# Two-layer decoder trunk: the up stage of the expert layers turned from channel-major to token-major

## The chip, the core and the metric

One core of a Trainium2 chip runs the whole kernel in one launch. The metric is device time in microseconds. A run is compared with runs of the kernel before on the same chip; the profile is one execution taken by the hardware profiler.

## What is computed

The model has two layers over 512 tokens of width 1024. Layer 0 is attention, then an expert layer (PEER); layer 1 is a gated MLP with causal spatial mixing (below: the gating stage), then another PEER. The part that matters here is PEER:

```python
def peer_layer(x, norm_g, w_query, sub_keys, expert_down, expert_up):
    hn = rms_norm(x, norm_g)
...
        idx = e1 * PEER_NKEYS + e2                 # 16 of 16384 experts for each token and head
        g = jax.nn.softmax(top, axis=-1)
        hid = jax.nn.gelu(jnp.einsum('td,thkd->thk', xb, expert_down[idx]))
        return jnp.einsum('thk,thkd->td', g * hid, expert_up[idx])
...
    return x + y
```

The gating stage that follows layer 0's PEER begins with `rms_norm(x, norm_g) @ w_in`.

## The kernel before, in words

**Two ways to the experts.** The first 128 tokens take only the experts that they need: rows of the down and up tables are gathered by indirect DMA (GpSimd's queue), dotted or summed on VectorE. The other 384 tokens take all 16384 experts densely, as 128 tiles of 128 experts, with a gate that is zero for the experts not chosen. The down stage makes GELU activations and stores them (`hid_scratch`); the gates are made by one-hot matmuls and stored too (`gate_scratch`). The up stage (`for v in range(PUP)`, in `peer_pe`, L1348) loads both back in 16 groups of 8 tiles and multiplies.

**Precision.** Every operand is split in a high part (a rounding cast) and a low part (the rest), and each product is three matmuls: high x high, high x low, low x high. So each weight tile of 128 x 1024 is loaded (`load_tile`, L232, SyncE's queue, a ring of 4), cast on ScalarE (`split_hi`, L239, a ring of 3, which waits until TensorE is done with the tile three back) and subtracted (`split_lo`, L245) on GpSimd, or, for odd tiles of the up stage, on VectorE. ScalarE and the low parts run two tiles ahead of TensorE.

**The up stage before.** Weights are stationary, activations move. A tile holds one block of 128 output channels and 8 blocks of 128 experts; `columns_step` (L270) issues 24 matmuls of 384 columns (tokens) into one bank:

```python
                pe.matmul(out, w_hi, x_hi[:, c, :], start=start and c == 0, stop=False)
                pe.matmul(out, w_hi, x_lo[:, c, :], start=False, stop=False)
                last = pe.matmul(out, w_lo, x_hi[:, c, :], start=False, stop=stop and c == DC - 1)
```

Tile v belongs to group v // 8 and channel block v % 8. Even channel blocks accumulate over all groups in their own banks; odd ones are added to the residual after each tile, so VectorE makes 68 adds per layer (L1566: 64 odd tiles and 4 even ones at the end). The first tile of a group waits for all eight gated slices of its group.

**VectorE's order in the up stage** (`peer_dve`, the loop at L1551), for tile v: the low part of weight tile v + 2 if it is odd (L245); one gate product for a slice of the next group (`gate_slice`, L1537); the add of tile v if it leaves its bank (L1566); the low part of that slice (`gated_lo`, L1543), which waits for ScalarE's cast of it (`gated_hi`, L1177); then one row sum, sometimes two, for the gathered tokens (`sum_row`, L1530), until v = 117. ScalarE's order: the high part of weight tile v + 2 (L239), then L1177. GpSimd's: the low part of weight tile v + 2 if it is even (L245), then the gathers of up rows (L1260), each after a row sum. All engines run their instructions in this written order.

**After the loop.** The gathered tokens' sum (`acc`, two banks) is copied, turned by eight transposes (after tile 120) and added to the residual, which is kept channel-major (`xt`, 128 channels x 8 blocks x 512 tokens).

**The step from layer 0's up stage to the gating stage.** Under the last eight up tiles, block by block as its last add is done: `raw_hi` (L317, ScalarE) and `raw_lo` (L322, VectorE) make the operand, `norm_square` (L313, ScalarE) squares it and `norm_sum` (L341, GpSimd) sums. `sgu_pe` (L1679) then runs 16 steps of `rows_step` (L283: tokens stationary, 512 weight columns moving, four banks). After step 0 TensorE totals the squares (`norm_total`, L343), after step 1 it spreads the inverse root (`norm_spread`, L354); ScalarE then copies it out (`norm_rs`, L331) and casts eight normalized blocks, all between two weight tiles. SyncE loads the spatial weights and biases (L1591, L1592) once all adds of the layer are counted, since they lie where the routing data was. GpSimd begins the stage with a wait for that load and a mask (L1654), then takes low parts. At the end of layer 1 eight stores of the residual's blocks (L1783) follow its last adds.

## Time and profile before

| | us |
|---|---|
| median of 3 runs | 3166.25 |
| lowest, highest | 3165.57, 3171.68 |
| the profiled execution, its own time | 3171.12 |
| its span, first to last instruction | 3169.4 |

The span is what the views below divide; 1.7 us lie around it. "Busy" is time in which an engine executes; register, semaphore and DMA-issuing instructions are not counted. PE is TensorE's matmuls, DVE VectorE, ACT ScalarE, POOL GpSimd, SPq SyncE's queue; L245 is line 245 of the kernel before. The matmuls' ends are modelled, so the distance between their starts tells more than a duration.

### The profile page before, as it was taken

Reading aid. Unit: us, or ns where it says so; the run is one execution under the profiler, and the core shown is the slowest. Engines: PE = TensorE matmul, PEld = TensorE weight load, DVE = VectorE, ACT = ScalarE, POOL = GpSimd, SP = SyncE. Lnnn points to the kernel's source line nnn. Section 1 sums busy time; section 2 is a strip of 40 time slices with the busy share of each in tenths; the row PEclk is TensorE's granted clock in tenths of the full one; section 3 lists DMA queues with packets and bytes.
Section 4 is the critical chain, followed back from the end, with each engine's and each line's share of the span. In section 5 each row is a group of like instructions: output and inputs, shape, how many; then the busy total and the mean of one; then the engine's idle time right before and its main releaser. Section 6 shows DMA issues by size and latency. Waiting matters only on the chain.

```text
span 3169.4 us, 46588 instructions
## 1 busy us (share of the span) xinstructions
PE 3109.2 (98%) x17852; PEld 2952.2 (93%) x17852; DVE 2234.0 (70%) x4043; ACT 1374.0 (43%) x2507; POOL 1901.3 (60%) x1072
## 2 busy tenths in 40 slices
PE   8998999999999999999999999999999999999999
PEld 6766899999999999999988888999999999999999
DVE  5455556997775699999842323779967747999996
ACT  4354323336886333333343332333378853333332
POOL 3322547996656666666454654589866666666663
PEclk9998999999999999999999999999999999999999
DMA  3211237998999899999633222388989998999994
GB/s 130 74 34 35 99 104 253 317 327 274 342 335 349 327 354 357 345 357 352 242 107 100 80 100 90 126 293 319 315 304 342 341 362 319 342 360 351 346 349 169
DMA packets 260509, 801.86 MB, mean 253 GB/s; under 512 B 24000, under 2 KB 73152, under 8 KB 260032
## 3 DMA queue, kind: packets, MB, share of 16 engines
q1 hardware_dynamic: 186560, 530.41, 47.7%
q0 software_dynamic: 73728, 268.47, 22.3%
q8 instruction: 142, 2.33, 0.3%
q14 instruction: 79, 0.65, 0.1%
HBM read 699.17 MB, written 99.61 MB: 252 GB/s over the span
## 4 chain that ended last, share of the span: by engine, by line
PE 60%; DVE 30%; issue 5%; ACT 4%; POOL 1%; DMA 1%; DVEq 0%; ACTq 0%; SPq 0%; POOLq 0%
PE banks L278 14%; PE banks L279 14%; PE banks L280 14%; DVE banks L1530 7%; DVE arena L1537 6%; PE banks L1325 5%; DVE weights_lo L245 3%; ACT operand_hi L1177 3%; DVE arena L1397 2%; PE banks L295 1%; PE banks L296 1%; PE banks L297 1%; DVE gathered_rows L1397 1%; DVE arena L1472 1%; PE banks L1290 1%
## 5 line engine op out<-in xcount | busy, mean ns | idle before, releaser
L245 POOL TENSOR_TENSOR weights_lo<-raw_ring,weights_hi 128x1024 fp32r<-128x1024 f32 x497 | 1213.0, 2441 | 869.6 <-ACT weights_hi L239 867.7
L278 PE MATMUL banks<-operand_hi,weights_hi 128*128 128x384 f32 (+1 forms) x4664 | 1608.4, 345 | 13.9 <-DVE operand_lo L1543 10.1
L279 PE MATMUL banks<-operand_lo,weights_hi 128*128 128x384 f32 (+1 forms) x4664 | 1593.0, 342 | 0.0
L280 PE MATMUL banks<-operand_hi,weights_lo 128*128 128x384 f32 (+1 forms) x4664 | 1592.9, 342 | 0.0
L278 PEld LDWEIGHTS banks<-operand_hi,weights_hi 128*128 128x128 f32 x4664 | 877.6, 188 | 42.8 <-DVE operand_lo L1543 13.7
L279 PEld LDWEIGHTS banks<-operand_lo,weights_hi 128*128 128x128 f32 x4664 | 877.8, 188 | 22.2 <-issue 1.4
L280 PEld LDWEIGHTS banks<-operand_hi,weights_lo 128*128 128x128 f32 x4664 | 877.2, 188 | 22.7
L239 ACT CAST weights_hi<-raw_ring 128x1024 fp32r<-128x1024 f32 x624 | 651.8, 1045 | 269.2 <-PE banks L280 218.0
L1177 ACT CAST operand_hi<-arena 128x384 fp32r<-128x384 f32 x256 | 130.6, 513 | 655.7 <-DVE arena L1537 649.7
L1215 ACT ACTIVATE arena<-banks 128x384 f32<-128x384 f32 x256 | 125.9, 492 | 545.7 <-PE banks L280 539.7
L1537 DVE TENSOR_TENSOR arena<-arena 128x384 f32<-128x384 f32 x256 | 320.5, 1256 | 2.5 <-DMA arena<-gate_scratch 2.5
L1260 POOL DMA_INDIRECT arena<-up,side x146 | 195.1, 1336 | 121.6 <-DVE banks L1530 110.7
L1183 ACT ACTIVATE arena<-operand_hi,side 128x128 f32<-128x128 f32 x768 | 235.3, 394 | 0.0
L1514 DVE TENSOR_TENSOR operand_hi<-banks,side 128x1024 fp32r<-128x1024 f32 x96 | 117.5, 1224 | 149.3 <-PE banks L1325 149.2
L1543 DVE TENSOR_TENSOR operand_lo<-arena,operand_hi 128x384 fp32r<-128x384 f32 x256 | 145.1, 569 | 100.9 <-ACT operand_hi L1177 89.6
L1325 PE MATMUL banks<-arena,operand_hi 128*128 128x128 f32 x1536 | 188.0, 276 | 1.6 <-ACT arena L1194 1.6
L1325 PEld LDWEIGHTS banks<-arena,operand_hi 128*128 128x128 f32 x1536 | 183.6, 192 | 4.2 <-issue 2.5
L1530 DVE SCALAR_TENSOR_TENSOR banks<-arena,side,banks 128x1024 f32<-128x1024 f32 x144 | 184.8, 1283 | 1.3
L1397 DVE CUSTOM_DVE_ANT_0 arena<-arena,banks 128x1024 f32<-128x1024 f32 x126 | 152.2, 1216 | 24.0 <-DMA arena<-down,side 22.2
L245 DVE TENSOR_TENSOR weights_lo<-raw_ring,weights_hi 128x1024 fp32r<-128x1024 f32 x127 | 155.0, 1220 | 6.1 <-ACT weights_hi L239 6.0
L1248 POOL DMA_INDIRECT arena<-down,side x126 | 131.0, 1040 | 24.6 <-issue 12.7
L1260 POOL DMA_INDIRECT gathered_rows<-up,side x74 | 97.5, 1318 | 64.7 <-DVE banks L1530 59.1
(202 smaller groups left out, 2861.9 us busy)
## 6 DMA issues: line engine op xcount, KB each, us to landing
raw_ring<-weight_tiles SPq DMA_DIRECT2D x624, 512.0 KB, 5.0
gate_scratch<-arena SPq DMA_DIRECT2D x24, 2048.0 KB, 14.4
arena<-gate_scratch SPq DMA_DIRECT2D x128, 384.0 KB, 8.7
hid_scratch<-arena SPq DMA_DIRECT2D x60, 768.0 KB, 7.2
arena<-hid_scratch SPq DMA_DIRECT2D x120, 384.0 KB, 6.6
arena<-up,side POOLq DMA_INDIRECT x146, 8.0
residual<-x_t SPq DMA_DIRECT2D x4, 512.0 KB, 7.9
arena<-key_t SPq DMA_DIRECT2D x2, 1024.0 KB, 4.8
```

Source lines behind the costliest of these rows:

```text
L239: act.copy(wh[:, n % WRING, :], raw[:, n % RING, :]).then_inc(hi_split, 1)
L245: eng.tensor_tensor(wl[:, b, :], raw[:, n % RING, :], wh[:, b, :].bitcast(F32), ALU.subtract).then_inc(done, 1)
L278: pe.matmul(out, w_hi, x_hi[:, c, :], start=start and c == 0, stop=False)
L279: pe.matmul(out, w_hi, x_lo[:, c, :], start=False, stop=False)
L280: last = pe.matmul(out, w_lo, x_hi[:, c, :], start=False, stop=stop and c == DC - 1)
L1177: act.copy(up_hi[g % 2][:, j, :], hid_in[1 - g % 2][:, j, :]).then_inc(s.gated_hi, 1)
L1183: last = act.mul(oh2[:, u % 2, t, :], eq2[:, u % 2, t, :].bitcast(F32), columns_t[:, 2, 8 * u + t:8 * u + t + 1])
L1260: pool.indirect_dma_start(ring[UP_ORDER[j % UP_RING]], None, up_rows[layer], bass.IndirectOffsetOnAxis(ap=experts[:, j:j + 1], axis=0)).th ...
L1325: last = pe.matmul(out[:, t, :], oh1[:, b, tk, :].bitcast(F32), oh2[:, b, tk, :], start=t == 0, stop=True, skip_group_check=True)
L1397: dve.tensor_tensor_reduce(out=row, in0=row, in1=x_rows, scale=1.0, scalar=0.0, op0=ALU.mult, op1=ALU.add, accum_out=hid_g[:, k:k + 1]).th ...
L1530: dve.scalar_tensor_tensor(out=acc, in0=row, scalar=hid_g[:, j:j + 1], in1=acc, op0=ALU.mult, op1=ALU.add).then_inc(s.row_summed, 1)
L1537: dve.tensor_tensor(hid_in[b][:, j, :].rearrange("p (n t) -> p n t", n=GATE_BLOCKS), hid_in[b][:, j, :].rearrange("p (n t) -> p n t", n=GA ...
```

## The change

The up stage holds activations stationary and moves weights. The host packs a tile as 128 experts x 1024 channels. For each tile and each of three blocks of 128 tokens, TensorE issues six matmuls of 512 columns (`up_products`) into two of six banks, which accumulate over all 128 tiles: 18 matmuls per tile. Tile v waits only for gated slice v. The result is token-major.

- The 68 adds per layer go. In place of them VectorE and ScalarE copy six banks to `made` (`take_made`).
- The last two tiles are run by halves of the channels: half 0 of both, then half 1 of both, so that half 0 is copied under half 1.
- Layer 0: 24 transposes (`turn_made`) bring `made` back to channels, 12 before the last 9 matmuls, 12 within the gating stage's first step, and eight adds put it into the residual. Squares, sums, total and spread of the norm move into the gating stage's steps 0 to 2: ScalarE squares after its first weight cast there, GpSimd sums after its first low part there, TensorE totals after step 1 and spreads after step 2.
- Layer 1: the output is token-major. 32 products with the identity load the residual into the six banks and the gathered tokens' two banks ahead of the first tile; results go out in seven stores.
- The banks of the gating stage and of the queries are renumbered to fit.

```diff
 def peer_act(act, layer):
...
             for v in range(PUP):
-                ahead_hi(act, n0 + PQ + PDOWN + v)
+                if v < PUP - 1:
+                    ahead_hi(act, n0 + PQ + PDOWN + v)
...
-                elif layer == 0 and v % 8:
...
-                    raw_hi(act, sn, c, G_SGU, 0)
-                    norm_square(act, sn, c)
+            for half in range(2):
+                act.wait_ge(s.up_made, was["up_made"] + 3 * half + 2)
...
+                act.copy(made[:, half, 1, :], ps[:, UP_BANKS[half][1], :]).then_inc(s.made_act, 1)
+                if half == 0:
+                    ahead_hi(act, n0 + PQ + PDOWN + PUP - 1)
+                if layer == 0:
+                    for c in range(4 * half, 4 * half + 4):
...
+                        act.wait_ge(s.added, c + 1)
+                        raw_hi(act, sn, c, G_SGU, 0)
 def peer_pe(pe, layer):
...
+            if layer == 1:
+                pe.wait_ge(s.dotted, was["dotted"] + P)
+                for c in range(DC):
+                    last = pe.matmul(acc[:, c // 4, c % 4 * P:(c % 4 + 1) * P], xt[:, c, 0:G], ident, start=c % 4 == 0, stop=c % 4 == 3,
+                                     skip_group_check=True)
+                last.then_inc(s.acc_ready, 1)
+                for tt in range(1, TT):
+                    if tt == 2:
+                        pe.wait_ge(s.gelu_done, was["gelu_done"] + PDOWN)
+                    for c in range(DC):
+                        pe.matmul(ps[:, UP_BANKS[c // 4][tt - 1], c % 4 * P:(c % 4 + 1) * P], xt[:, c, tt * P:(tt + 1) * P], ident,
+                                  start=c % 4 == 0, stop=False, skip_group_check=True)
+            def up_products(v, tt, halves):
...
+                for i, (a, w) in enumerate(((a_hi, wh), (a_hi, wl), (a_lo, wh))):
+                    for half in halves:
+                        last = pe.matmul(ps[:, UP_BANKS[half][tt - 1], :], a, w[:, b, half * 512:(half + 1) * 512],
+                                         start=layer == 0 and v == 0 and i == 0, stop=v == PUP - 1 and i == 2, skip_group_check=True)
-            for v in range(PUP):
...
-                columns_step(pe, u0 + v, ps[:, up_bank(v), 0:TD], up_hi[g % 2], up_lo[g % 2],
...
+            for v in range(PUP - 2):
+                wait_lo(pe, u0 + v)
+                pe.wait_ge(s.gated_lo, was["gated_lo"] + v + 1)
+                for tt in range(1, TT):
...
+                    last = up_products(v, tt, (0, 1))
+                last.then_inc(tiles_done, 1)
...
+            for half in range(2):
+                for v in (PUP - 2, PUP - 1):
...
+                        if v == PUP - 2 and layer == 0:
+                            turn_made(pe, 0)
 def peer_dve(dve, layer):
...
-                if leaves_bank(v):
-                    dve.wait_ge(tiles_done, u0 + v + 1)
-                    dve.tensor_tensor(xt[:, k, G:T], xt[:, k, G:T], ps[:, up_bank(v), 0:TD], ALU.add).then_inc(s.added, 1)
...
+            take_made(0)
+            if layer == 1:
+                take_made(1)
+                return
+            for c in range(4):
+                add_made(c)
+            raw_lo(dve, sn, 0, G_SGU, 0)
+            raw_lo(dve, sn, 1, G_SGU, 0)
+            take_made(1)
+            raw_lo(dve, sn, 2, G_SGU, 0)
+            raw_lo(dve, sn, 3, G_SGU, 0)
+            add_made(4)
+            for c in range(5, DC):
+                add_made(c)
+                raw_lo(dve, sn, c - 1, G_SGU, 0)
+            raw_lo(dve, sn, DC - 1, G_SGU, 0)
 def sgu_sp(sp):
...
-            sp.wait_ge(peer.added, ADDS)
+            sp.wait_ge(peer.added, DC)
 def sgu_act(act):
-            act.wait_ge(peer.added, ADDS)
-            raw_hi(act, sn, DC - 1, G_SGU, 0)
-            norm_square(act, sn, DC - 1)
-            norm_root(act, sn)
             for s in range(SGU_V):
                 ahead_hi(act, N_SGU + s)
+                if s == 0:
+                    for c in range(DC):
+                        norm_square(act, sn, c)
                 if s == 1:
+                    norm_root(act, sn)
+                if s == 2:
                     norm_rs(act, sn, spread_rs)
 def sgu_pool(pool):
...
             for s in range(SGU_V + SGU_U):
                 ahead_lo(pool, N_SGU + s)
-                if s == 1:
+                if s == 0:
+                    for c in range(1, DC - 1):
+                        norm_sum(pool, sn, c)
+                if s == 2:
 def sgu_pe(pe):
...
+            def bank_free(tt):
+                pe.wait_ge(peer.added, tt + 1)
+                if tt == 2:
+                    turn_made(pe, 1)
...
-                if s == 0:
+                if s == 1:
                     norm_total(pe, sn)
-                if s == 1:
+                if s == 2:
                     norm_spread(pe, sn)
```

## Rows read from the trace of the kernel before

**Rows 1.** The page: busy time of each engine, share of the span, instructions.
```profile
PE 3109.2 (98%) x17852; PEld 2952.2 (93%) x17852; DVE 2234.0 (70%) x4043; ACT 1374.0 (43%) x2507; POOL 1901.3 (60%) x1072
```
**Rows 2.** The page: the chain that ended last, by engine.
```profile
PE 60%; DVE 30%; issue 5%; ACT 4%; POOL 1%; DMA 1%; DVEq 0%; ACTq 0%; SPq 0%; POOLq 0%
```
**Rows 3.** Windows: stretch, length, busy time (instructions), granted clock, DMA share, GB/s.
```profile
1070.00:1235.00 165.00, 165.00 (x954) 1.00 0.94 350
1575.75:1576.54 0.79, 0.79 (x9) 1.00 0.00 0
1645.00:1745.00 100.00, 100.00 (x443) 1.00 0.30 95
1975.16:1978.73 3.57, 3.57 (x33) 1.00 0.01 3
...
1371.40:1439.50 68.10, 66.90 (x384) 66.49 (x384) 62.24 (x67) 23.47 (x33) 43.17 (x27) 1.00 0.95 352
1634.88:1642.04 7.16, 7.16 (x24) 5.74 (x25) 6.31 (x7) 3.05 (x5) 4.92 (x2) 0.76 0.47 150
```
**Rows 4.** Timeline of TensorE: start, duration, line, tile; idle time before, releaser.
```profile
1372.32 0.44 PE L278 MATMUL banks<-operand_hi,weights_hi 128*128 128x384 f32 x1 [1.16 <-DVE operand_lo L1543]
...
1440.39 0.45 PE L278 MATMUL banks<-operand_hi,weights_hi 128*128 128x384 f32 x1 [1.17 <-DVE operand_lo L1543]
```
**Rows 5.** Timeline of all engines but TensorE over two up tiles of layer 0.
```profile
1381.08 2.40 POOL L245 TENSOR_TENSOR weights_lo<-raw_ring,weights_hi 128x1024 fp32r<-128x1024 f32 x1 [1.23 <-ACT weights_hi L239]
1381.75 2.15 DVE L1537 TENSOR_TENSOR arena<-arena 128x384 f32<-128x384 f32 x1
...
1383.93 0.51 ACT L1177 CAST operand_hi<-arena 128x384 fp32r<-128x384 f32 x1 [2.93 <-DVE arena L1537]
...
1384.47 0.56 DVE L1543 TENSOR_TENSOR operand_lo<-arena,operand_hi 128x384 fp32r<-128x384 f32 x1 [0.58 <-ACT operand_hi L1177]
...
1387.28 0.55 DVE L1537 TENSOR_TENSOR arena<-arena 128x384 f32<-128x384 f32 x1
...
1387.74 0.55 DVE L1566 TENSOR_TENSOR residual<-residual,banks 128x384 f32<-128x384 f32 x1
...
1387.86 0.51 ACT L1177 CAST operand_hi<-arena 128x384 fp32r<-128x384 f32 x1 [2.47 <-DVE arena L1537]
1388.28 1.05 ACT L239 CAST weights_hi<-raw_ring 128x1024 fp32r<-128x1024 f32 x1
1388.41 0.56 DVE L1543 TENSOR_TENSOR operand_lo<-arena,operand_hi 128x384 fp32r<-128x384 f32 x1
...
1389.41 2.40 POOL L245 TENSOR_TENSOR weights_lo<-raw_ring,weights_hi 128x1024 fp32r<-128x1024 f32 x1 [1.24 <-ACT weights_hi L239]
```
**Rows 6.** Timeline of GpSimd: low parts of up tiles 4 and 120, layer 0.
```profile
1075.20 2.40 POOL L245 TENSOR_TENSOR weights_lo<-raw_ring,weights_hi 128x1024 fp32r<-128x1024 f32 x1 [5.61 <-ACT weights_hi L239]
...
1567.23 2.40 POOL L245 TENSOR_TENSOR weights_lo<-raw_ring,weights_hi 128x1024 fp32r<-128x1024 f32 x1 [5.92 <-ACT weights_hi L239]
```
**Rows 7.** Timeline of TensorE and of ScalarE, beginning of layer 1's up stage.
```profile
2625.61 0.45 PE L278 MATMUL banks<-operand_hi,weights_hi 128*128 128x384 f32 x1 [0.58 <-ACT arena L1215]
...
2634.27 1.05 ACT L239 CAST weights_hi<-raw_ring 128x1024 fp32r<-128x1024 f32 x1 [0.84 <-PE banks L280]
```
**Rows 8.** Timeline of VectorE, GpSimd, ScalarE and TensorE, beginning of the gating stage.
```profile
1605.95 0.56 DVE L1566 TENSOR_TENSOR residual<-residual,banks 128x384 f32<-128x384 f32 x1
1607.30 0.75 DVE L322 SCALAR_TENSOR_TENSOR operand_lo<-residual,gain_columns,operand_hi 128x512 fp32r<-128x512 f32 x1 [0.79 <-ACT operand_hi L317]
...
1612.25 1.09 POOL L1654 TENSOR_SCALAR_AFFINE_SELECT side<-side 128x1024 f32<-128x1024 f32 x1 [5.22 <-DMA side<-b_sp]
...
1619.61 0.59 ACT L331 COPY arena<-banks 128x512 f32<-128x512 f32 x1 [4.20 <-PE banks L357]
...
1634.88 0.47 PE L295 MATMUL banks<-weights_hi,operand_hi 128*128 128x512 f32 x1 [4.39 <-POOL weights_lo L245]
```
**Rows 9.** Timeline of GpSimd: a sum of squares beside VectorE's work, and alone.
```profile
1605.29 1.75 POOL L341 TENSOR_TENSOR arena<-arena 128x512 f32<-128x512 f32 x1
...
1840.97 1.29 POOL L341 TENSOR_TENSOR arena<-arena 128x512 f32<-128x512 f32 x1
```

More of the change, by code:

```diff
@@ L1270, in peer_pool @@
                         gather_up(j)
-                c = h - PDOWN - PUP + DC - 1
-                if layer == 0 and c >= 1:
-                    norm_sum(pool, sn, c)
         def peer_pe(pe, layer):
@@ L1360, in peer_pe, with turn_made @@
                             turn.then_inc(s.acc_turned, 1)
+            for half in range(2):
+                for v in (PUP - 2, PUP - 1):
+                    if half == 0:
+                        wait_lo(pe, u0 + v)
+                        pe.wait_ge(s.gated_lo, was["gated_lo"] + v + 1)
+                    for tt in range(1, TT):
+                        last = up_products(v, tt, (half,))
+                        if v == PUP - 1 and (half == 0 or tt < TT - 1):
+                            last.then_inc(s.up_made, 1)
+                    if half == 1:
+                        last.then_inc(tiles_done, 1)
+                        if v == PUP - 2 and layer == 0:
+                            turn_made(pe, 0)
+        def turn_made(pe, half):
+            pe.wait_ge(peer.made_act, half + 1)
+            pe.wait_ge(peer.made_dve, 2 * half + 2)
+            pe.wait_ge(peer.rows_added, 2)
+            for k in range(4):
+                for tt in range(TT - 1):
+                    last = pe.transpose(ps[:, TURN_BANKS[half][k], tt * P:(tt + 1) * P], made[:, half, tt, k * P:(k + 1) * P], ident)
+                last.then_inc(peer.made_turned, 1)
         def peer_dve(dve, layer):
@@ L1525, in sum_row @@
                 dve.wait_ge(up_gathered[j % UP_RING], 16 * (layer * UP_COUNT[j % UP_RING] + j // UP_RING + 1))
+                if j == 0 and layer == 1:
+                    dve.wait_ge(s.acc_ready, was["acc_ready"] + 1)
+                    dve.scalar_tensor_tensor(out=acc, in0=row, scalar=hid_g[:, 0:1], in1=acc, op0=ALU.mult, op1=ALU.add).then_inc(s.row_summed, 1)
+                    return
                 if j == 0:
@@ L1554, in peer_dve @@
                     split_lo(dve, u0 + v + AHEAD, lo_dve)
-                if v == RANK_TILE[-1] + 4:
+                if v == RANK_TILE[-1] + 4 and layer == 0:
                     for half in range(2):
@@ L1570, in peer_dve, with take_made, add_made @@
                     sum_row(j)
+            def take_made(half):
+                for q in (0, 2):
+                    if half == 1 and q == 2:
+                        dve.wait_ge(tiles_done, u0 + PUP)
+                    else:
+                        dve.wait_ge(s.up_made, was["up_made"] + 3 * half + q + 1)
+                    dve.tensor_copy(made[:, half, q, :], ps[:, UP_BANKS[half][q], :]).then_inc(s.made_dve, 1)
+            def add_made(c):
+                dve.wait_ge(s.made_turned, c + 1)
+                dve.tensor_tensor(xt[:, c, G:T], xt[:, c, G:T], ps[:, SGU_BANKS[c], 0:TD], ALU.add).then_inc(s.added, 1)
+            take_made(0)
+            if layer == 1:
+                take_made(1)
+                return
+            for c in range(4):
[10 more added lines that the diff above has]
+            raw_lo(dve, sn, DC - 1, G_SGU, 0)
         sv = arena[:, 0:8192].rearrange("p (t v) -> p t v", t=TT)
@@ L1778, in _ @@
             peer_sp(sp, 1)
-            for c in range(DC):
-                sp.wait_ge(peer.added, WAS[1]["added"] + adds_to(PUP - DC + c))
-                if c % 4 == 0:
-                    sp.wait_ge(peer.rows_added, WAS[1]["rows_added"] + c // 4 + 1)
-                sp.dma_start(out_t[:, c, :], xt[:, c, :]).then_inc(out_stored, 16)
-            sp.wait_ge(out_stored, 16 * DC)
+            sp.wait_ge(peer.acc_copied, WAS[1]["acc_copied"] + 1)
+            sp.dma_start(out[0:G, :], pair[:, :, :].rearrange("p b t -> p (b t)")).then_inc(out_stored, 16)
+            for half in range(2):
+                for q in range(TT - 1):
+                    if q == 1:
+                        sp.wait_ge(peer.made_act, WAS[1]["made_act"] + half + 1)
+                    else:
+                        sp.wait_ge(peer.made_dve, WAS[1]["made_dve"] + 2 * half + q // 2 + 1)
+                    sp.dma_start(out[G + q * P:G + (q + 1) * P, half * 512:(half + 1) * 512], made[:, half, q, :]).then_inc(out_stored, 16)
+            sp.wait_ge(out_stored, 16 * 7)
         @block.scalar
```

76 lines of the change are left out of this document (35 added, 41 removed).

## The prediction

> **What bounds the kernel now.** I began with the busy times [rows 1]: TensorE is busy 98% of the span, VectorE 70%, so the first guess is that TensorE is the bound and that cheaper matmuls are worth their full price. The chain of work that ended last [rows 2] contradicts that: 30% of it is VectorE's. So I read where TensorE waits in the up stage. In the windows [rows 3], 16 up tiles took 68.10 us with TensorE busy for 66.90, at the full granted clock; the timeline [rows 4] shows the rest as one wait of 1.16 us every 16 tiles, always for VectorE's low part of a gated activation (L1543). A wait that returns with a fixed distance says that something else runs slightly slower than TensorE.
>
> The timeline of the other engines shows what [rows 5]. It is a ring without TensorE. GpSimd takes the low part of an even weight tile (L245, 2.40 us from 1381.08). VectorE's next gate product (L1537), 0.55 us when alone, starts at 1381.75 and needs 2.15 us: it ends 0.42 after GpSimd does. Only then can ScalarE cast the gated activation (L1177, 1383.93) and, in its own order, the next weight tile. VectorE goes on with L1543, a row sum, the odd weight tile's low part and the next product (1387.28); ScalarE casts that one (1387.86) and then the high part of the next even tile (L239, 1388.28), on which GpSimd starts again at 1389.41. One turn is 8.33 us for two tiles; TensorE needs 2 x 4.16 = 8.32. The two are all but equal, and this is the trap of the profile. Some turns hold a second row sum, so the mean is longer: from tile 4's low part at 1075.20 to tile 120's at 1567.23 [rows 6] are 58 turns, 8.48 us each. ScalarE waits for TensorE only at the stage's two ends (in layer 1 last at 2634.27 [rows 7]; layer 0 has the same pattern). In between the ring paces itself, and TensorE follows.
>
> **The matmuls.** In an undisturbed window TensorE issued about 952 matmuls of 384 columns in 165 us, and about 441 of 512 columns in 100 us (the counts [rows 3] hold two that only reach into the window): 173.3 and 226.7 ns each. Both are columns at 2.4 GHz plus 13.3 ns. An up tile is 24 x 173.3 = 4.16 us now and 18 x 226.7 = 4.08 us after: 0.08 us per tile, 20.5 us over 256 tiles, if TensorE sets the pace. The 512-column window is the gating stage's, which also holds tokens stationary and changes banks, so I take its rate as it is.
>
> **What reaches the end in layer 0.** Nothing in the ring changes: the same casts, products, low parts, row sums and gathers in the same order, so the DMA demand per unit of time stays too. What leaves VectorE is the add to the residual (L1566), 68 per layer. In the ring it runs from 1387.74 to 1388.29, and the L1543 behind it starts at 1388.41, just after ScalarE's cast ends at 1388.37 [rows 5]. The add is hidden under that cast; removing it shortens the turn by nothing. So low parts come when they came before. What TensorE can gain is its distance: today it needs all eight gated slices within a group's first tile, afterwards tile v needs only slice v, and the weights bind. Tile 120's low part is ready at 1567.23 + 2.40, so tile 120 starts at 1569.8. Before, it started at about 1571.7 (the last tile ended at 1605.8, just before the add at 1605.95 [rows 8]; minus 8 tiles of 4.16 and eight transposes, 0.79 [rows 3]). The gain is 1.9, plus 8 x 0.08 = 0.6 for the last tiles, minus twelve new transposes at 0.1, 1.2: **the stage ends 1.2 us earlier**. Call that end E.
>
> **The start of the gating stage.** Today squares (ScalarE) and their sums (GpSimd) are made tile by tile beneath the last eight up tiles; afterwards no column block is complete until the end, and they queue. Step by step:
> - VectorE's raw low parts (L322, 0.75 each) must wait for the adds of half 0 and for GpSimd's low part of gating tile 1, whose cast waits for up tile 126; that ends at about E + 0.2. Two raw low parts follow: TensorE starts at E + 1.7, and waits 1.7.
> - The second twelve transposes stand inside the first step: 1.2. They finish near E + 5.8. Copies and the first raw low parts lie beneath TensorE's own work. The four last adds (0.56) alternate with casts and low parts, so the last one ends near E + 8.8.
> - SyncE loads the spatial weights and biases only after that add. GpSimd waits for them before anything else: today 1606.51 to 1612.25, 5.7 us [rows 8], so E + 14.5. Then the mask (1.09), the low part of gating tile 2 (2.40), and only then six sums. A sum takes 1.29 with VectorE idle [rows 9], as it then is: E + 25.7. ScalarE's squares beyond the third wait for these sums, and its next weight cast behind the squares.
> - TensorE has done two steps (2 x 24 x 226.7 ns = 10.9) and the transposes by E + 13.8 and waits there for the total of the norm: 11.9.
> - After its 4.39 us wait at 1634.88, the next 24 matmuls took 7.16 us instead of 5.44 and the granted clock was 0.76 [rows 3, 8]. I charge one such loss, 1.7.
> - The old wait at 1634.88 stays: it lies 15.3 behind the copy at 1619.61 [rows 8], with two steps in between then as now.
>
> Sum: 1.7 + 1.2 + 11.9 + 1.7 = **16.5 us later**, minus the 1.2.
>
> **Layer 1.** 32 products load the residual into the banks first. Sixteen like them took 3.57 us [rows 3], so 7.15. They cover today's opening wait for the last GELU (0.58 idle [rows 7], 0.7 lost in all). ScalarE's cast at 2634.27 waits for TensorE's second tile, which now ends 5.9 later: the ring starts 5.9 later and then paces itself. At the end TensorE has the 1.9 and 0.6 of layer 0 and saves the eight transposes, 0.8: 5.9 - 3.3 = **2.6 later**. The turn of the accumulated rows is gone, and the tail is a copy of 512 instead of an add of 384 columns ahead of the last store: 0.1. SyncE issues 7 stores instead of 8; the last is as large as before.
>
> **Sum.** -1.2 + 16.5 + 2.7 = +18.0 us on the profiled 3171.12, so 3189; that execution lies 4.9 above the median of the runs, and on the median it is 3184. Bounds: sums at the 1.75 of a disturbed one (1605.29 [rows 9]) give +2.8; the clock loss between none and two, -1.7 to +1.7; layer 1 between a hidden preload, -2.6, and the full 5.9, +3.3. That makes 3178 to 3192 for this case.
>
> **Rivals.**
> - *The ring gives way, faster.* Without 68 adds per layer VectorE (62.24 of 68.1 us busy in the steady stretch) might shorten the turn below 8.16, and TensorE would set the pace. For it: VectorE is nearly full. Against it: the add ends before the result VectorE waits for anyway. Each layer would gain 10.2 from its tiles, the opening wait, 0.7, and the waits like those of [rows 4], five in a layer, some 6.5 with their restarts: 17.4. Layer 0 pays 1.2 for transposes, layer 1 7.15 less 0.8 for the preload: with +16.5 and the tail's 0.1 the time is 3155. It breaks even with my +18 if a turn shrinks by 18 / 116 = 0.16 us. Chance 0.12. The Trainium skill, TensorE: Matmul & The Clock Gate, section Back-to-back issue gap, gives a fixed part of about 2.5 ns per warm matmul beside its columns; by that the tiles would save 3.8 us instead of 20.5 and this rival would end near 3171. The 13.3 ns in two widths of this trace decides against it.
> - *The norm is covered.* If the sums were done before TensorE gets there, only 1.7 + 1.2 remain: 3171. For it: today this chain costs no wait until 1634.88. Against it: GpSimd's order of work. Chance 0.12.
> - *The clock.* TensorE now pauses once a turn. Did the clock fall each time as at 1634.88, 116 turns would cost 1.7 each: some 3380. Against it: pauses of 1.16 us left it at 1.00 [rows 3, 4]. Chance 0.02. The same page, section A second HAM failure mode: psum-queue depth-cycling, reports such oscillation for 512-column matmuls that cycle through banks; the gating stage does that here at 1.00.
>
> **How the numbers follow.** My case has 0.72, 0.02 is left for the unforeseen. A measurement of this kernel can tell about 0.2%, 6.3 us, from no change: faster means below 3160, slower above 3172.6. The range 3169 to 3193 holds my case and the covered norm, and leaves out the faster ring and the clock.
>
> **What would show it.** Right: GpSimd's L245 in the up stage still every 8.3 us; up matmuls 226.7 ns apart with small waits for weight tiles instead of one per 16 tiles; TensorE idle some 12 us for GpSimd's sums after two gating steps; layer 1's ring about 6 us later against its stage's start. Wrong: L245 every 8.16 us, ScalarE's L239 waiting for TensorE in mid-stage, or no wait at the norm's total.

## The result and the profile after

The changed kernel took 3187.32 us in the median of four runs (3186.26 to 3196.98), the kernel before 3167.01 (3165.57 to 3171.68) beside it: a ratio of 1.0068, 95% interval 1.0056 to 1.008, or 20.3 us **slower**. The profiled execution took 3186.26 us with a span of 3184.5, which is only 15.1 more than the span of before, because the execution of before that was profiled reached the end of layer 0's down stage late: its last GELU there stands at 1064.87 us, that of the changed kernel at 1059.25, and the change touches nothing ahead of it but the numbers of some banks. In traces of kernels whose code is the same up to that point it lies anywhere from 1054.8 to 1065.1. So traces are compared from there on, stage by stage, by starts of ScalarE's instructions:

| from, to | before | after | difference |
|---|---|---|---|
| last GELU of layer 0's down stage, cast of its last up tile | 528.60 | 525.45 | -3.2 |
| that cast, cast of the gating stage's 17th weight tile | 97.73 | 118.78 | +21.1 |
| that cast, last GELU of layer 1's down stage | 933.87 | 933.93 | +0.1 |
| that GELU, cast of layer 1's last up tile | 528.86 | 531.68 | +2.8 |
| sum | 2089.06 | 2109.84 | +20.8 |

Busy times and, behind them, the chain that ended last, after (they answer to [rows 1, 2]):

```profile
PE 3112.8 (98%) x16396; PEld 2753.9 (86%) x16396; DVE 2178.3 (68%) x3921; ACT 1376.9 (43%) x2511; POOL 1897.8 (60%) x1072
```
```profile
PE 55%; DVE 32%; issue 5%; ACT 4%; POOL 2%; DMA 1%; DVEq 0%; SPq 0%; ACTq 0%; POOLq 0%
```

VectorE lost 56 us of work and its share of the chain rose. TensorE is as busy as before with cheaper matmuls: its row is stretched by waiting, since a matmul that is held back counts as longer (in the window below 290 matmuls, which need 65.7 us at 226.7 ns, count as 67.13). The ring shows in the timeline of all engines but TensorE, two up tiles of layer 0 (it answers to [rows 5]; L234 is the low part of a weight tile, L228 its cast, L1583 the gate product, L1168 its cast, L1589 its low part, L1576 a row sum):

```profile
1374.35 2.39 POOL L234 TENSOR_TENSOR weights_lo<-raw_ring,weights_hi 128x1024 fp32r<-128x1024 f32 x1 [1.24 <-ACT weights_hi L228]
1375.02 2.14 DVE L1583 TENSOR_TENSOR arena<-arena 128x384 f32<-128x384 f32 x1
...
1377.20 0.51 ACT L1168 CAST operand_hi<-arena 128x384 fp32r<-128x384 f32 x1 [2.92 <-DVE arena L1583]
...
1378.22 1.28 DVE L1576 SCALAR_TENSOR_TENSOR banks<-arena,side,banks 128x1024 f32<-128x1024 f32 x1
...
1380.54 0.55 DVE L1583 TENSOR_TENSOR arena<-arena 128x384 f32<-128x384 f32 x1
...
1381.13 0.51 ACT L1168 CAST operand_hi<-arena 128x384 fp32r<-128x384 f32 x1 [2.46 <-DVE arena L1583]
...
1381.55 1.05 ACT L228 CAST weights_hi<-raw_ring 128x1024 fp32r<-128x1024 f32 x1
1381.68 0.56 DVE L1589 TENSOR_TENSOR operand_lo<-arena,operand_hi 128x384 fp32r<-128x384 f32 x1 [0.58 <-ACT operand_hi L1168]
...
1382.68 2.40 POOL L234 TENSOR_TENSOR weights_lo<-raw_ring,weights_hi 128x1024 fp32r<-128x1024 f32 x1 [1.24 <-ACT weights_hi L228]
1383.54 1.29 DVE L1576 SCALAR_TENSOR_TENSOR banks<-pair,side,banks 128x1024 f32<-128x1024 f32 x1
```

One turn is 1382.68 - 1374.35 = 8.33 us, as before. The add is gone between L1583 and L1589, and VectorE now idles 0.58 there, until ScalarE's cast is done. TensorE follows the ring, two tiles later in the same turn (its timeline, even tiles 8.33 apart, although their 36 matmuls need 36 x 226.7 ns = 8.16):

```profile
1385.13 0.72 PE L1362 MATMUL banks<-weights_hi,operand_hi 128*128 128x512 f32 x2
...
1393.46 0.74 PE L1362 MATMUL banks<-weights_hi,operand_hi 128*128 128x512 f32 x2
```

The difference, 0.17, stands at the start of the even tile and is not recorded as idle: the starts around its first matmul are 0.26 and 0.34 us apart (0.25 and 0.34 a turn later) instead of 0.23. The window of that stretch (columns as in [rows 3]) has TensorE at the full granted clock all the same:

```profile
1374.80:1442.90 68.10, 67.13 (x290) 53.36 (x289) 58.50 (x59) 23.47 (x32) 43.14 (x27) 1.00 0.96 358
```

GpSimd's low parts of up tiles 4 and 120 (they answer to [rows 6]):

```profile
1068.58 2.40 POOL L234 TENSOR_TENSOR weights_lo<-raw_ring,weights_hi 128x1024 fp32r<-128x1024 f32 x1 [4.61 <-ACT weights_hi L228]
...
1560.59 2.40 POOL L234 TENSOR_TENSOR weights_lo<-raw_ring,weights_hi 128x1024 fp32r<-128x1024 f32 x1 [5.92 <-ACT weights_hi L228]
```

The 58 turns between them take 8.48 us each, as before to the second decimal.

The start of the gating stage, timeline of TensorE, then of GpSimd (L1401 the new transposes, L284 the first matmul of a step or of what follows a wait, L336 and L339 the total of the norm, L346 its spread, L1727 the mask, L330 the sums):

```profile
1594.71 1.48 PE L1401 MATMUL banks<-constants,arena 128*128 128x128 f32 x12
...
1599.71 0.50 PE L284 MATMUL banks<-weights_hi,operand_hi 128*128 128x512 f32 x1 [1.46 <-DVE operand_lo L311]
...
1624.35 1.87 PE L336 MATMUL banks<-constants,arena 128*128 128x1 f32 x8 [12.10 <-POOL arena L330]
1626.08 1.85 PE L339 MATMUL banks<-constants,arena 128*128 128x1 f32 x8
1627.79 0.77 PE L284 MATMUL banks<-weights_hi,operand_hi 128*128 128x512 f32 x1
...
1635.70 1.05 PE L346 MATMUL banks<-constants,small 128*128 128x128 f32 x8
...
1651.98 0.79 PE L284 MATMUL banks<-weights_hi,operand_hi 128*128 128x512 f32 x1 [4.30 <-POOL weights_lo L234]
```
```profile
1612.65 1.09 POOL L1727 TENSOR_SCALAR_AFFINE_SELECT side<-side 128x1024 f32<-128x1024 f32 x1 [14.21 <-DMA side<-b_sp]
1613.71 2.34 POOL L234 TENSOR_TENSOR weights_lo<-raw_ring,weights_hi 128x1024 fp32r<-128x1024 f32 x1
1616.00 8.29 POOL L330 TENSOR_TENSOR arena<-arena 128x512 f32<-128x512 f32 x6
```

GpSimd waits 14.21 us for the biases, masks, takes one low part and only then sums; TensorE waits 12.10 us for that and comes back at half its clock. The windows of what follows each of the two long waits (columns as in [rows 3]; the eighth is the granted clock):

```profile
1624.35:1635.70 11.35, 11.35 (x40) 9.76 (x41) 0.34 (x2) 2.56 (x4) 4.72 (x2) 0.63 0.28 92
1651.98:1659.70 7.72, 7.72 (x24) 6.21 (x25) 4.77 (x8) 3.14 (x5) 5.18 (x2) 0.69 0.40 136
```

The same stretch from total to spread in the kernel before, which had no wait ahead of it:

```profile
1611.24 0.95 PE L347 MATMUL banks<-constants,arena 128*128 128x1 f32 x8
1612.05 1.03 PE L350 MATMUL banks<-constants,arena 128*128 128x1 f32 x8
1612.94 0.49 PE L295 MATMUL banks<-weights_hi,operand_hi 128*128 128x512 f32 x1
...
1618.52 1.05 PE L357 MATMUL banks<-constants,small 128*128 128x128 f32 x8
```

7.28 us there, 11.35 after: the half clock costs 4.1 us, 1.7 of it in the sixteen instructions of the total (eight matmuls of one column, each of which shows as two).

Layer 1's start, timelines of TensorE and of ScalarE (they answer to [rows 7]):

```profile
2637.21 1.95 PE L1345 MATMUL banks<-constants,residual 128*128 128x128 f32 x16
2638.99 5.52 PE L1352 MATMUL banks<-constants,residual 128*128 128x128 f32 x48
```
```profile
2648.68 1.05 ACT L228 CAST weights_hi<-raw_ring 128x1024 fp32r<-128x1024 f32 x1 [8.25 <-PE banks L1362]
...
2652.76 1.06 ACT L228 CAST weights_hi<-raw_ring 128x1024 fp32r<-128x1024 f32 x1 [0.75 <-PE banks L1362]
```

Each of the 32 products shows as two instructions. The cast that waits for TensorE last comes 18.5 us later than its counterpart at 2634.27, while the down stage before it ended 12.3 later (2637.41 against 2625.07): the ring starts 6.2 us later.

### The profile page after: what moved, and what is told of

Read it like the earlier page. It is cut to its first block, busy times and chain, and to the rows that moved or that the text cites. A ratio compares the mean times of both kernels' runs of the same rounds, so it can differ in the third digit from the quotient of the medians.

```text
span 3184.5 us, 43666 instructions
## 1 busy us (share of the span) xinstructions
PE 3112.8 (98%) x16396; PEld 2753.9 (86%) x16396; DVE 2178.3 (68%) x3921; ACT 1376.9 (43%) x2511; POOL 1897.8 (60%) x1072
## 4 chain that ended last, share of the span: by engine, by line
PE 55%; DVE 32%; issue 5%; ACT 4%; POOL 2%; DMA 1%; DVEq 0%; SPq 0%; ACTq 0%; POOLq 0%
PE banks L267 10%; PE banks L268 10%; PE banks L269 10%; DVE banks L1576 8%; PE banks L1362 8%; DVE arena L1583 7%; PE banks L1321 5%; DVE weights_lo L234 3%; ACT operand_hi L1168 3%; DVE arena L1439 2%; PE banks L284 1%; PE banks L285 1%; PE banks L286 1%; DVE gathered_rows L1439 1%; DVE arena L1514 1%
## 5 line engine op out<-in xcount | busy, mean ns | idle before, releaser
L234 POOL TENSOR_TENSOR weights_lo<-raw_ring,weights_hi 128x1024 fp32r<-128x1024 f32 x497 | 1213.0, 2441 | 878.6 <-ACT weights_hi L228 876.5
L267 PE MATMUL banks<-operand_hi,weights_hi 128*128 128x384 f32 (+1 forms) x2616 | 920.1, 352 | 2.6 <-POOL weights_lo L234 1.7
L269 PE MATMUL banks<-operand_hi,weights_lo 128*128 128x384 f32 (+1 forms) x2616 | 906.8, 347 | 0.0
L268 PE MATMUL banks<-operand_lo,weights_hi 128*128 128x384 f32 (+1 forms) x2616 | 906.8, 347 | 0.0
L228 ACT CAST weights_hi<-raw_ring 128x1024 fp32r<-128x1024 f32 x624 | 651.5, 1045 | 274.7 <-PE banks L269 186.0
L267 PEld LDWEIGHTS banks<-operand_hi,weights_hi 128*128 128x128 f32 x2616 | 492.3, 188 | 26.2 <-POOL weights_lo L234 2.1
L268 PEld LDWEIGHTS banks<-operand_lo,weights_hi 128*128 128x128 f32 x2616 | 492.3, 188 | 22.0 <-issue 1.4
L269 PEld LDWEIGHTS banks<-operand_hi,weights_lo 128*128 128x128 f32 x2616 | 491.8, 188 | 22.4
L1362 PE MATMUL banks<-weights_hi,operand_hi 128*128 128x512 f32 x1536 | 486.7, 397 | 9.5 <-DVE weights_lo L234 8.9
L1362 PE MATMUL banks<-weights_lo,operand_hi 128*128 128x512 f32 x1536 | 476.1, 390 | 0.0
L1362 PE MATMUL banks<-weights_hi,operand_lo 128*128 128x512 f32 x1536 | 475.4, 389 | 0.0
L1168 ACT CAST operand_hi<-arena 128x384 fp32r<-128x384 f32 x256 | 130.5, 513 | 655.4 <-DVE arena L1583 655.4
L1362 PEld LDWEIGHTS banks<-weights_lo,operand_hi 128*128 128x128 f32 x1536 | 288.3, 188 | 61.5
L1583 DVE TENSOR_TENSOR arena<-arena 128x384 f32<-128x384 f32 x256 | 324.7, 1272 | 1.2 <-DMA arena<-gate_scratch 1.2
L1589 DVE TENSOR_TENSOR operand_lo<-arena,operand_hi 128x384 fp32r<-128x384 f32 x256 | 145.2, 570 | 158.8 <-ACT operand_hi L1168 158.8
```

What stands on the lines that cost most here:

```text
L228: act.copy(wh[:, n % WRING, :], raw[:, n % RING, :]).then_inc(hi_split, 1)
L234: eng.tensor_tensor(wl[:, b, :], raw[:, n % RING, :], wh[:, b, :].bitcast(F32), ALU.subtract).then_inc(done, 1)
L1168: act.copy(up_hi[g % 2][:, j, :], hid_in[1 - g % 2][:, j, :]).then_inc(s.gated_hi, 1)
L1362: last = pe.matmul(ps[:, UP_BANKS[half][tt - 1], :], a, w[:, b, half * 512:(half + 1) * 512], start=layer == 0 and v == 0 and i == 0, stop ...
L1583: dve.tensor_tensor(hid_in[b][:, j, :].rearrange("p (n t) -> p n t", n=GATE_BLOCKS), hid_in[b][:, j, :].rearrange("p (n t) -> p n t", n=GA ...
```

## The experiments

All times are medians beside runs of the kernel before on the same chip (3170.13 us beside the lag, the mask later, the sums and the preload spread; 3167.84 beside all four edits, lag with mask and sums, the extra add and the lag on the kernel before; 3167.76 beside the total later, the repeated kernel and the change again). The stage columns are the first, second and fourth line of the table above; by these the same kernel repeats within 0.3 us.

| run | us | ratio to before (95%) | layer 0 up | gating | layer 1 up |
|---|---|---|---|---|---|
| before | | | 528.6 | 97.7 | 528.9 |
| the change | 3187.32 | 1.0068 (1.0056 to 1.008) | 525.4 | 118.8 | 531.7 |
| the change again | 3190.68 | 1.0074 (1.0058 to 1.0089) | 525.3 | 119.0 | 531.6 |
| extra add | 3186.62 | 1.0075 (1.0052 to 1.0098) | 525.3 | 119.0 | 531.5 |
| lag | 3157.45 | 0.9958 (0.9944 to 0.9972) | 510.9 | 119.5 | 517.2 |
| lag, on the kernel before | 3156.10 | 0.996 (0.9945 to 0.9976) | 521.7 | 97.8 | 521.7 |
| mask later | 3181.52 | 1.0039 (1.0025 to 1.0054) | 525.2 | 112.5 | 531.6 |
| mask later, sums on VectorE | 3178.30 | 1.003 (1.0019 to 1.0042) | 525.4 | 108.8 | 531.7 |
| preload spread | 3183.12 | 1.0045 (1.0028 to 1.0062) | 525.5 | 119.0 | 526.5 |
| all four edits | 3149.25 | 0.9942 (0.9928 to 0.9955) | 511.0 | 109.5 | 518.4 |
| lag, mask later, sums | 3152.16 | 0.9945 (0.993 to 0.996) | 511.0 | 109.4 | 517.2 |
| the same again | 3150.82 | 0.9945 (0.9931 to 0.9959) | 510.9 | 109.4 | 517.2 |
| the same, total later | 3141.73 | 0.9924 (0.991 to 0.9938) | 511.0 | 103.8 | 517.2 |

**The theory** has three parts: a ring without TensorE paces both up stages, so neither the removed adds nor the cheaper matmuls count; the norm that moved into the gating stage is late because of GpSimd's order; the preload of layer 1 delays the ring's start.

**Cutting the ring.** ScalarE's cast of a gated slice and VectorE's low part of it come one tile later:

```diff
-                if v // 8 + 1 < GROUPS:
-                    gated_hi(v // 8 + 1, v % 8)
+                if 1 <= v <= 8 * (GROUPS - 1):
+                    gated_hi((v - 1) // 8 + 1, (v - 1) % 8)
...
-                if g + 1 < GROUPS:
-                    gated_lo(g + 1, k)
+                if 1 <= v <= 8 * (GROUPS - 1):
+                    gated_lo((v - 1) // 8 + 1, (v - 1) % 8)
```

> The changed kernel, with one edit in both up stages: ScalarE's cast of a gated slice and VectorE's low part of it come one tile later in their orders, so that the high part of the next even weight tile no longer stands behind VectorE's newest gate product. Same work, same transfers. Theory (a ring without TensorE paces the stage): the ring is cut, GpSimd's low parts come every 8.16 us in mid-stage instead of 8.33 to 9.8, each up stage loses about 13 us (539 against 128 x 18 x 226.7 ns = 522 plus some 3 for its ends), the kernel comes to about 3161 (3156 to 3167). Rival A (the transfers, busy 0.95 in mid-stage, set the pace): the low parts stay at 8.3 us and more, 3184 to 3189. Rival B (VectorE's work itself fills the turn): turns with one row sum fall to 8.16, those with two stay near 9.7, gain under 8 us in all.

It took 3157.45 us. Timeline of ScalarE and GpSimd in it, one even tile, and the window of the steady stretch:

```profile
1370.30 1.05 ACT L228 CAST weights_hi<-raw_ring 128x1024 fp32r<-128x1024 f32 x1 [2.62 <-PE banks L1362]
...
1371.43 2.39 POOL L234 TENSOR_TENSOR weights_lo<-raw_ring,weights_hi 128x1024 fp32r<-128x1024 f32 x1 [2.08 <-ACT weights_hi L228]
```
```profile
1371.40:1439.50 68.10, 68.10 (x302) 56.37 (x302) 63.89 (x61) 23.80 (x33) 45.95 (x28) 1.00 0.97 371
```

The cast of a weight tile now waits for TensorE in mid-stage, which it did nowhere between the ends of the stage before. GpSimd's low parts come every 8.16 us from tile 4 on, the turns with two row sums included, and each up stage is 14.5 us shorter. The DMA engines moved 371 GB/s instead of the 358 of the changed kernel's window above, and VectorE was busy for 63.89 us instead of 58.50: the transfers had not set the pace, and VectorE's own work had not either.

**The add put back**, where the add to the residual had stood, for 55 odd tiles of each layer:

```diff
+                if v % 2 == 1 and 2 < v < 112:
...
+                    dve.tensor_tensor(side[:, 0:TD], side[:, 0:TD], ps[:, 5, 0:TD], ALU.add).then_inc(extra, 1)
```

> The changed kernel, with an add of 384 columns from a bank put back on VectorE for odd tiles 3 to 111 of both layers, in the place where the add to the residual stood (into memory that nothing reads). Theory (the add lies under ScalarE's cast): the ring's turn stays at 8.33 us, the kernel at 3187 (3184 to 3191). Rival (what VectorE executes sets the turn): 55 adds of 0.47 to 0.55 us per layer lengthen it to about 8.8, the kernel to 3240 or so.

It took 3186.62 us, and no stage moved by more than 0.3 us. Timeline of VectorE in it:

```profile
1380.59 0.55 DVE L1584 TENSOR_TENSOR arena<-arena 128x384 f32<-128x384 f32 x1
1381.06 0.54 DVE L1612 TENSOR_TENSOR side<-side,banks 128x384 f32<-128x384 f32 x1
1381.72 0.56 DVE L1590 TENSOR_TENSOR operand_lo<-arena,operand_hi 128x384 fp32r<-128x384 f32 x1
```

The low part begins 1.13 us after the product with the add between them and 1.14 without it (above, L1583 to L1589). The add was hidden under the cast.

**The same lag in the kernel before.** There the last slice of a group is not held back, as the first tile of the next group needs all eight.

```diff
+        def lagged(v):
+            k = v % 8
+            return [k - 1] * (k > 0) + [k] * (k == 7)
...
-                    gated_hi(v // 8 + 1, v % 8)
+                    for k in lagged(v):
+                        gated_hi(v // 8 + 1, k)
...
-                    gated_lo(g + 1, k)
+                    for m in lagged(v):
+                        gated_lo(g + 1, m)
```

> The kernel before, with the same lag of one tile for ScalarE's cast and VectorE's low part of a gated slice (the last slice of a group is not held back). Theory (TensorE's 8.32 us for two tiles was as slow as the ring): only the waits of the turns with two row sums go, at most 6.5 us per layer, the kernel comes to 3154 to 3162, and the rest of what the lag gave the changed kernel was its cheaper matmuls. Rival A (the lag is worth the same 28 us here): 3139. Rival B (nothing): 3167.

It took 3156.10 us: 7 us less per up stage, a little over the 6.5 that was expected at most, and half of the 14.5 that the lag gave the changed kernel. In the window below TensorE is busy throughout, as it is in the changed kernel with the lag.

```profile
1371.40:1439.50 68.10, 68.10 (x395) 68.10 (x394) 60.17 (x69) 24.99 (x34) 43.38 (x27) 1.00 0.95 360
```

So 8.32 us for two tiles is TensorE's own pace in the kernel before, and 8.16 in the changed one. The difference of the layer 0 stages with the ring cut, 521.7 - 510.9 = 10.8, is what the matmuls save: 128 x 0.08 = 10.2, and the opening wait. The medians of the two kernels with the lag, 3157.45 and 3156.10, stand 12.7 and 11.7 us below the kernel before on their chips and do not tell them apart. The stages do: the changed kernel's up stages are 10.8 and 4.5 us shorter, its gating stage is 21.8 longer, so that with the lag alone the cheaper matmuls fall 6.5 us short of paying for the norm and the preload.

**The mask later.** GpSimd's wait for the spatial weights and its mask go behind its fifth weight tile of the gating stage:

```diff
         def sgu_pool(pool):
-            pool.wait_ge(g_ws_loaded, 32)
-            pool.affine_select(out=ws, ...)
...
+                if s == 4:
+                    pool.wait_ge(g_ws_loaded, 32)
+                    pool.affine_select(out=ws, ...)
```

> The changed kernel, with GpSimd's wait for the spatial weights and its mask moved from the start of the gating stage to behind its fifth weight tile. Theory (the wait for the norm's total hangs on GpSimd's order: load, mask, low part, sums): the low part of gating tile 2 starts about 5 us earlier (behind ScalarE's cast instead of behind the mask), the sums too, TensorE's wait for them falls from 12.1 to about 7.1 us, the kernel to about 3182. Rival (the sums are late because of ScalarE's squares, which wait for the sums in turn): wait 12, 3187.

It took 3181.52 us; TensorE's wait for the total is 7.18 us, and the gating stage 6.2 us shorter: 4.9 from the wait, the rest from less half-clock work behind the two waits (10.66 us from total to spread and 7.18 for the 24 matmuls behind the old wait, instead of 11.35 and 7.79). Timeline of GpSimd in it:

```profile
1609.59 2.40 POOL L234 TENSOR_TENSOR weights_lo<-raw_ring,weights_hi 128x1024 fp32r<-128x1024 f32 x1 [10.24 <-ACT weights_hi L228]
1611.94 8.33 POOL L330 TENSOR_TENSOR arena<-arena 128x512 f32<-128x512 f32 x6
```

**The sums on VectorE**, added to that:

```diff
-                if s == 0:
-                    for c in range(1, DC - 1):
-                        norm_sum(pool, sn, c)
...
         def sgu_dve(dve):
+            for c in range(1, DC - 1):
+                norm_sum(dve, sn, c)
             norm_inverse(dve, sn)
```

> As the kernel with the mask moved, and the six sums of squares of the gating stage's norm are made by VectorE, which is idle there, instead of GpSimd. Theory: a sum takes about 0.7 instead of 1.4 us and waits for no weight tile; the total is ready near 1616, TensorE's wait falls to about 4 us, the kernel to about 3178. Rival (another wait takes its place: the low part of gating tile 2 or 3 is late next): TensorE's wait changes its releaser and stays above 7 us, 3182 or more.

It took 3178.30 us; the wait is 3.42 us, the gating stage another 3.8 us shorter. Timeline of VectorE and of TensorE:

```profile
1609.40 5.92 DVE L330 TENSOR_TENSOR arena<-arena 128x512 f32<-128x512 f32 x6 [1.24 <-ACT arena L302]
```
```profile
1615.38 0.94 PE L336 MATMUL banks<-constants,arena 128*128 128x1 f32 x4 [3.42 <-DVE arena L330]
```

The six sums take 5.92 us there and 8.33 on GpSimd; the total still follows right on them. Five of them take 0.69 us each, as expected; the first takes 1.95, beside a low part that GpSimd makes from 1608.39 to 1610.79. In this profiled execution 5.2 us were lost again in layer 1's down stage, where TensorE waits for VectorE's routing (5.22 us instead of 2.63 before its transposes at L1335). Of the two executions of the kernel with lag and sums one lost as much there and the other nothing, so that is not the edit's. Why this wait is 2.6 to 3.3 us longer in some executions, and the stage 5.2 to 5.7, stays open.

**The preload spread.** 24 of the 32 identity products of layer 1 come one behind each of tiles 16 to 39:

```diff
-                for tt in range(1, TT):
...
-                        pe.matmul(ps[:, UP_BANKS[c // 4][tt - 1], ...], xt[:, c, tt * P:(tt + 1) * P], ident,
-                                  start=c % 4 == 0, stop=False, skip_group_check=True)
...
+                if layer == 1 and 16 <= v < 16 + 3 * DC:
+                    tt, c = 1 + (v - 16) // DC, (v - 16) % DC
+                    pe.matmul(ps[:, UP_BANKS[c // 4][tt - 1], ...], xt[:, c, tt * P:(tt + 1) * P], ident,
+                              start=False, stop=False, skip_group_check=True)
```

> The changed kernel, in layer 1 the 24 identity products that load the residual into the six banks come one per tile behind tiles 16 to 39 instead of ahead of tile 0 (the eight for the gathered tokens stay). Theory (the preload delays the ring's start, TensorE has slack later): the ring of layer 1 starts 5.4 us earlier against its stage, the kernel comes to about 3182 (3181 to 3184, as far as the slack of tiles 16 to 39 holds the products). Rival (the preload is not what layer 1 pays for, or TensorE has no slack): 3187.

It took 3183.12 us, and layer 1's up stage is 531.69 - 526.55 = 5.1 us shorter; no other stage moved.

**All four edits together, and the same without the spread:**

> The edits of the first four runs together: the lag of one tile, the mask later, the sums on VectorE, the identity products spread. Theory: the cut ring (28 us by the trace of that run against the changed kernel's) and the sums (10) add up; the spread products (5.4) do not, because TensorE now paces layer 1 and does them in any place: 3187 - 38 = 3149 (3145 to 3153). Rival A: all three add up, 3144. Rival B: VectorE's routing in layer 1's down stage gives back 5 us more, as it did in the run with the sums on VectorE: 3154.

> The same without the spread: the identity products stand ahead of tile 0 again. Theory (TensorE paces layer 1, their place does not matter): within 2 us of the run with all edits, 3149. Rival (the ring's start still counts): 5 us slower than it.

3149.25 and 3152.16 us; the second kernel again took 3150.82 (its expectation, with that of the changed kernel again, stands below). The medians do not tell the two apart. The stages do: with the spread layer 1's up stage is 1.2 us longer, not 5 shorter. Timeline of GpSimd with all edits, two neighbouring turns with spread products:

```profile
2689.66 2.39 POOL L234 TENSOR_TENSOR weights_lo<-raw_ring,weights_hi 128x1024 fp32r<-128x1024 f32 x1 [2.36 <-ACT weights_hi L228]
2698.36 2.40 POOL L234 TENSOR_TENSOR weights_lo<-raw_ring,weights_hi 128x1024 fp32r<-128x1024 f32 x1 [3.49 <-ACT weights_hi L228]
```

Such a turn takes 8.70 us instead of 8.16: two products cost 0.54. Once TensorE paces the stage, work that is moved into its slack finds none.

**The total later.** On the kernel with lag and sums, TensorE totals the norm after step 2 instead of 1 and spreads it after step 3 instead of 2; the copy and casts behind it follow one tile later, and the weight tile of step 6 is cast, and its low part taken on GpSimd, ahead of them:

```diff
-                if s == 1:
+                if s == 2:
                     norm_total(pe, sn)
-                if s == 2:
+                if s == 3:
                     norm_spread(pe, sn)
...
-                ahead_hi(act, N_SGU + s)
+                if s != 4:
+                    ahead_hi(act, N_SGU + s)
...
-                if s == 2:
+                if s == 3:
                     norm_rs(act, sn, spread_rs)
+                    ahead_hi(act, N_SGU + 4)
...
```

> The kernel with the lag and the sums on VectorE, and with the gating stage's total of the norm behind step 2 instead of 1, its spread behind step 3 instead of 2, and the copy and casts that follow it one weight tile later. Theory (half of what the norm costs TensorE is the half granted clock behind its idle, the term that the prediction took too small): TensorE no longer idles before the total, so the idle of 3.4 us goes and with it the half-clock work behind it (some 4 us), against about 1 us each for the low part of gating tile 3 and for the copy of the spread: 6 us less than the kernel without this edit, 3146. Rival (the copy and casts push a later weight tile back by as much): no difference, 3152.

> The kernel with the lag and the sums on VectorE once more, as the one that the run with the later total is compared with on the same chip: 3152.

> The changed kernel, unchanged, on the chip of the runs beside it: 3187, 20 us above the kernel before.

It took 3141.73 us, the fastest here, against 3150.82 beside it. The gating stage accounts for 109.43 - 103.75 = 5.7 us of that, and neither up stage moved. The remaining 3.4 of the medians are not shown to be the edit's: the two profiled executions are already 8.0 us apart at layer 0's last GELU, ahead of anything that the edit touches. Timeline of TensorE in it:

```profile
1600.87 0.95 PE L336 MATMUL banks<-constants,arena 128*128 128x1 f32 x8
1601.67 1.03 PE L339 MATMUL banks<-constants,arena 128*128 128x1 f32 x8
1608.15 1.05 PE L346 MATMUL banks<-constants,small 128*128 128x128 f32 x8
...
1609.88 0.50 PE L284 MATMUL banks<-weights_hi,operand_hi 128*128 128x512 f32 x1 [0.68 <-ACT arena L320]
```

No idle stands before the total, and from total to spread TensorE needs 7.28 us again, the number of the kernel before, not 11.35. The copy of the spread costs 0.68. The wait of before [rows 8] is still there, three steps later and 4.17 us long instead of 4.39, and the 24 matmuls behind it take 8.29 us instead of 7.16. That 1.1, the 24 transposes (2.5), the wait for raw low parts (1.45 of recorded idle) and the copy make 5.7 of the 6.0 us by which the gating stage is still longer than before. Against the kernel before with its own lag this kernel is 10.8 and 4.5 us shorter in the up stages and 6.0 longer in the gating stage, 9.3 better in all by the stages.

The change, run again beside it, came to 3190.68 us, 22.9 above the kernel before.

## Why the prediction held, and where it missed

The direction and the size held: +18.0 was forecast, +20.3 measured. By the terms of its sum, read from the two traces:

| term | forecast | measured |
|---|---|---|
| end of layer 0's up stage | -1.2 | -2.0 |
| wait for raw low parts | 1.7 | 1.6 |
| twelve transposes in step 0 | 1.2 | 1.3 |
| wait for the norm's total | 11.9 | 12.2 |
| half clock after the waits | 1.7 | 4.7 |
| old wait of 4.4 us | stays | 4.3 |
| later start of layer 1's ring | 5.9 | 6.2 |
| the rest of layer 1, tail included | -3.2 | -3.4 |

The measured terms add up to 20.5, the stages of the traces to 20.8. That the total came so close owes something to luck: the clock cost 3.0 more than forecast, and layer 0's up stage gave 0.8 back. Three of the forecast's sums do not come out of its own terms: 1.9 + 0.6 - 1.2 is 1.3 and not 1.2; 7.15 less 0.7 and two tiles of 0.08 is 6.3 and not 5.9 (6.2 was measured); and the lower bounds, -1.7 and -2.6 from 3184, end at 3180 and not at 3178.

- **The ring.** Its turn is 8.33 us with and without the adds, 8.48 in the mean of 58. The lag shows that the ring was the bound, and the adds put back show that their removal was worth nothing. The faster rival rested on the adds; they bought no time.
- **The matmuls.** 173.3 and 226.7 ns were the right prices: with the ring cut, two tiles take 8.32 and 8.16 us. The Trainium skill (TensorE: Matmul & The Clock Gate, Back-to-back issue gap) gives about 2.5 ns beside the columns of an isolated warm matmul; here, in the stage that TensorE paces alone, 13.3 ns stand beside the 213.3 of 512 columns, and the measurement decides.
- **The end of layer 0's up stage** was forecast from the stage's end only. TensorE's wait for the last GELU at the opening, which I charged as saved in layer 1, is gone in layer 0 too: tile 4's low part comes 1.0 us earlier against that GELU (1068.58 - 1059.25 = 9.3; before, 1075.20 - 1064.87 = 10.3). "Low parts come when they came before" was wrong by that.
- **The clock** is the mis-sized term. I charged one loss of 1.7 us, taken from 24 matmuls after a wait of 4.39. After the idle of 12.10 the sixteen instructions of the total ran at half clock first (3.44 us instead of 1.70), then the 24 matmuls of step 2 lost 2.3, and those behind the old wait 0.6 more than before (7.79 us instead of 7.16): 4.7. The upper bound that I gave, two losses of 1.7, was too low as well. The run with the later total confirms it from the other side: without the idle, total to spread takes 7.28 us.
- **The norm.** GpSimd's order and pace made 8.7 of the 12.1 us of wait: with the mask out of its way TensorE waits 7.18, with the sums on VectorE 3.42. The last 3.42 is left when GpSimd takes no part in the sums; it goes only with the total one step later. The rival in which the sums are covered fell.
- **Layer 1.** The preload delays the ring, and 24 of its 32 products out of the way give back 5.1.
- **The clock's rival** fell: the granted clock in the up stage stays at 1.00 with TensorE held back once a turn.

## What to carry to other kernels

Before a price per instruction is multiplied by its count, look for a period in the trace: if another set of engines repeats with the same or a slightly longer period than the engine that seems full, neither cheaper work on that engine nor work taken off a hidden place in the other may be worth anything, until the ring is cut. Here one cast that stands one place too early in ScalarE's order, with the low part behind it on VectorE, closed the ring; moving the two shortened the two up stages by 29 us in one kernel and 14 in the other. And work that is moved from under a busy stage to behind it must be costed in every in-order queue that it joins, with the half-clock time that the idle leaves behind.

## What the runs showed of the hardware

- After an idle of 12.10 us TensorE ran its next matmuls at half clock: the total and the step behind it took 11.35 us at a mean granted clock of 0.63, where 7.28 are needed at full clock. After 4.30 us 24 matmuls that need 5.44 took 7.79 us, at 0.69 in the window above; after 4.17 us, in the run with the later total, 8.29. A shorter idle saved little of this: after 7.18 us (mask later) total and step took 10.66, after 3.42 us (sums on VectorE) 10.59. The clock need not have fallen when the engine resumes: in the repeated kernel with lag and sums the granted clock was 1.00 in the idle of 3.42 us and in the first 0.91 us of matmuls behind it, and 0.53 in the 1.64 us after these. Only where no idle was left was the whole loss gone.
- VectorE's product of two operands in SBUF took 2.14 us when it began inside GpSimd's low part and 0.55 alone; it ended 0.42 after GpSimd did. Row sums (one operand in a bank) took 1.28 us outside GpSimd's low part and 1.29 inside it (L1576 in the timeline above). The Trainium skill (SBUF — State Buffer, Who interferes with whom) says that a VectorE instruction with two SBUF inputs contends with a GpSimd instruction that reads SBUF, and one with at most one such input does not; the trace agrees.
- A product of 128 columns in fp32 with the identity shows as two instructions and costs about 0.22 us; twelve transposes of the same size cost 1.23 together.
